# A 16-wide projection spread over four column groups of TensorE, and its expansion fed from four row groups

## The chip, the cores and the metric

The kernel runs on one core of a Trainium2 chip. The core's engines are called PE (TensorE, the matrix engine; its weight loads are listed apart as PEld), ACT (ScalarE), DVE (VectorE), POOL (GpSimd) and SP (SyncE, which here only starts transfers). Each runs its own list of instructions in order, and they wait for one another through counters (semaphores). The metric is the time of one execution on the device, in microseconds; several executions are timed, and their median counts. One further execution was recorded by the hardware profiler.

## What is computed

One decoder layer for 512 prompt tokens and 8 sample tokens, 520 in all, with width 1024, everything in 32-bit floats. The part that matters here is the forget gate of the gated linear attention (GLA) branch. Its logarithm comes from a low-rank pair of products:

```
proj = einsum('btd,dn->btn', hmix, w_in) + b_in
...                                   # alr: 16 columns of proj
la = log_sigmoid((alr @ gla_wa2 + gla_ba)) / 16
...
o, S_new = gla_fn(qh, kh, vh, heads(la), S0)
```

`hmix` is 520 x 1024, the 16 columns of `w_in` give `alr` (520 x 16), and `gla_wa2` (16 x 512) expands it to four heads of 128 channels. The rest of the layer (an RG-LRU branch, the attention itself, a merge, and a mixture of 32 experts) is not touched.

## The kernel before

Activations lie transposed: channels on partitions, tokens along the row. `hT` holds `hmix` as 8 blocks of 128 channels (`KD` = 8) by 520 tokens (`NT`), and most products take the tokens in two halves of 260 (`HALF`). A 32-bit matmul in the program appears in the trace as two instructions on PE and two weight loads.

The order of the work is written out by hand, engine by engine. PE's results go to three PSUM slots of two banks each, used in turn by a fixed list of jobs; `start(job)` waits until the job three places earlier has been read out (`slot_free`), `done` counts the job as finished (`job_done`), and `await_job` on another engine waits for that. ACT's `link` lets an instruction signal and makes ACT wait for that signal before it goes on.

The jobs around the change, in order: the products for the queries and keys (`block_products`, line 1949), then

- `("al", 0)`: the 16-wide projection. For each half and each of the 8 channel blocks one matmul with 16 stationary columns and 260 moving ones (line 1840 through `project`): 16 matmuls.
- ACT line 969 copies the 16 x 520 result with its bias into `al`, and lets PE go on through `al_ready`.
- `("la", 0..3)`: for each head two matmuls (line 2006) with 16 rows of `wa2` (128 columns) as stationary and 260 tokens of `al` as moving. ACT line 976 copies each head (128 x 520, with bias) to `L`; DVE and ACT then build the decays from `L` (line 1442 on).
- `("vs", g)` and `("v", j)`: the values, lines 2015 and 2023, in four column groups and on the full array.

The operands come from the prologue. ACT's queue starts 14 small transfers into `packrows` (lines 868 and 870), one vector to a row or to a part of row `R_MISC`; PE waits for all 14 (`pack_in`), turns `packrows` (line 1854), and ACT copies the result to `fp`, where each vector is a column of per-partition numbers. That is PE's first work, and ACT's SiLU of the conditioning (line 883), which the modulation products need, follows it. POOL's queue starts the transfer of `wa2` (line 745) behind four for the block-diagonal gates, all on `bd_in`, for which PE waits at line 1941.

Of the kernel before, what the change touches and what calls it, by code (L numbers as in the profile page):

```python
# [43 lines left out]
RANK = 16  # L44
TAU = 16.0
# [111 lines left out]
def build(nc, t, outs):  # L157
# [6 lines left out]
    with ExitStack() as ctx:  # L164
# [238 lines left out]
        al_ready = sem("al_ready")  # L403
        nabs_ready = sem("nabs_ready")
# [306 lines left out]
        def _(pool):  # L711
# [33 lines left out]
            pool.dma_start(wa2[0:RANK, :], t["gla_wa2"][0]).then_inc(bd_in, 16)  # L745
# [104 lines left out]
        def _(sc):  # L850
# [18 lines left out]
            for c0, m, src in ((0, 512, t["gla_ba"]), (512, 256, t["gla_norm_g"]), (768, RANK, b_in[:, 5120:5136])):  # L869
                sc.dma_start(packrows[R_MISC:R_MISC + 1, c0:c0 + m], src).then_inc(pack_in, 16)  # L870
# [86 lines left out]
            for s in range(MERGES):  # L957
# [6 lines left out]
                for j in range(2):  # L964
# [4 lines left out]
            link(sc.activation(halves(al[0:RANK, :]), two_halves(("al", 0))[0:RANK], ACT.Identity,  # L969
                               bias=fp[0:RANK, 6, R_MISC:R_MISC + 1]))  # L970
            sc.sem_inc(freed(("al", 0)), 1)
            sc.sem_inc(al_ready, 1)
# [841 lines left out]
        def _(pe):  # L1814
# [35 lines left out]
            pe.wait_ge(pack_in, 16 * 14)  # L1850
# [67 lines left out]
            for g in range(2):  # L1918
# [12 lines left out]
                for c in range(4 * g, 4 * g + 4):  # L1931
                    project(("ry", c), w, (c % 4) * P, P, hT)
                    if c == 4 * g + 3:
                        last_of_tile(("ry", c))
                    if c == 0:
                        pe.wait_ge(bd_in, 16 * 5)
                    pe.wait_ge(xc_ready, c + 1)
                    for job, gate in (("ra", bd[0]), ("ri", bd[1])):
                        out = start((job, c))
                        for h in range(2):  # L1940
                            ins = pe.matmul(out[:, h, 0:HALF], gate[:, c, :], rg["xc"][c % 2][:, h * HALF:(h + 1) * HALF],
                                            start=True, stop=True)
                        done(ins)
                    late_modulation(("ry", c))
# [56 lines left out]
            project(("al", 0), alpha_w, 0, RANK, hT)  # L2001
            pe.wait_ge(al_ready, 1)
            for c in range(HEADS):
                out = start(("la", c))
                for h in range(2):
                    ins = pe.matmul(out[:, h, 0:HALF], wa2[0:RANK, c * P:(c + 1) * P], al[0:RANK, h * HALF:(h + 1) * HALF],
                                    start=True, stop=True)
                done(ins)
# [341 lines left out]
```

## Time and profile before

| | us |
|---|---|
| median of 3 runs | 1284.57 (1283.07 to 1287.01) |
| profiled execution, whole time | 1280.84 |
| its span in the trace | 1279.1 |
| PE busy | 1062.1 (83%) |
| DVE, ACT, POOL busy | 415.8, 286.7, 143.3 |

The span is what the trace covers, from the first instruction to the last; the whole time holds 1.7 us more around it. Busy times of engines overlap. PE matmuls are pipelined, so that one can be listed at 380 ns while the next begins 220 ns after it; what a row of such matmuls costs is the time from its first start to its last end.

### The profile page before, as it was taken

To read this page: it belongs to the slowest core of one execution; us is meant where nothing else is said; L and a number is where in the kernel's file an instruction comes from. 1 tells how busy PE (TensorE), PEld (TensorE's weight loads), DVE (VectorE), ACT (ScalarE), POOL (GpSimd) and SP (SyncE) were. 2 spreads that over 40 slices of the span, in tenths; PEclk is the share of its full clock that TensorE was granted. 3 is DMA by queue.
4 is the path that set the end of the run, shared out by engine and by line. 5 is a ranking of instruction groups with operands and counts; after the bars stand their busy time and mean duration, and the time that the engine had idled before them with its cause. 6 is when DMAs were issued, how large, how long until landed. Compare 5 with 4: busy or idle time off the path is not lost.

```text
span 1279.1 us, 23439 instructions
## 1 busy us (share of the span) xinstructions
PE 1062.1 (83%) x8674; PEld 727.0 (57%) x8675; DVE 415.8 (33%) x734; ACT 286.7 (22%) x524; POOL 143.3 (11%) x294
## 2 busy tenths in 40 slices
PE   5899999999999999999999858788886655565666
PEld 2687878744666788888745734455553322233332
DVE  4416476152454443436565610011110000000006
ACT  2247283050211401100032211112221111111112
POOL 0100000000000000000010032333332111112200
PEclk9899999999999999999999889999998777777877
DMA  9745432301636212334340875999999999999923
GB/s 371 241 149 197 163 125 63 133 1 67 201 113 197 100 66 85 112 132 148 118 169 33 350 290 229 423 425 415 423 422 425 425 423 424 425 425 424 422 105 155
DMA packets 70287, 307.39 MB, mean 240 GB/s; under 512 B 8278, under 2 KB 17703, under 8 KB 52148
## 3 DMA queue, kind: packets, MB, share of 16 engines
q1 hardware_dynamic: 64970, 296.14, 58.7%
q0 software_dynamic: 5152, 10.18, 2.3%
q8 instruction: 42, 0.69, 0.2%
q10 hardware_dynamic: 108, 0.26, 0.1%
q14 instruction: 15, 0.12, 0.0%
HBM read 295.20 MB, written 15.47 MB: 243 GB/s over the span
## 4 chain that ended last, share of the span: by engine, by line
PE 63%; DMA 20%; DVE 5%; issue 5%; SPq 5%; ACT 1%; DVEq 0%; POOL 0%; POOLq 0%; ACTq 0%
DMA mem<-in_we_up 18%; PE ps L1949 17%; PE ps L1840 13%; PE ps L2220 10%; PE ps L2152 4%; PE ps L2023 4%; PE ps L2229 4%; SPq L549 2%; PE ps L2048 1%; PE ps L2322 1%; PE ps L2212 1%; PE ps L1873 1%; DMA mem<-in_state_gla 1%; SPq L563 1%; PE ps L2278 1%
## 5 line engine op out<-in xcount | busy, mean ns | idle before, releaser
L2220 PE MATMUL ps<-mem 128*32 128x256 f32 x3008 | 210.3, 441 | 141.3 <-DMA mem<-in_we_up 107.5
L2220 PEld LDWEIGHTS ps<-mem 128*32 128x32 f32 x3008 | 124.3, 126 | 211.3 <-issue 181.1
L1949 PE MATMUL ps<-mem 128*128 128x260 f32 x1008 | 223.1, 383 | 2.1 <-PE ps L1949 2.1
L1840 PE MATMUL ps<-mem 128*128 128x260 f32 (+1 forms) x928 | 213.7, 388 | 5.0 <-ACTq L949 2.9
L1949 PEld LDWEIGHTS ps<-mem 128*128 128x128 f32 x1008 | 190.7, 190 | 34.0 <-issue 5.0
L1840 PEld LDWEIGHTS ps<-mem 128*128 128x128 f32 (+1 forms) x928 | 172.8, 189 | 42.2 <-issue 10.7
L1761 DVE TENSOR_TENSOR mem<-mem,ps 64x256 f32<-64x256 f32 x47 | 19.9, 423 | 387.2 <-ACT mem L1124 387.2
L2229 PE MATMUL ps<-mem 128*32 128x256 f32 x1504 | 93.2, 387 | 10.5 <-issue 10.1
L822 POOL DMA_INDIRECT pair_scratch<-mem x47 | 47.9, 1019 | 331.3 <-DVE mem L1754 331.3
L1134 ACT ACTIVATE mem<-mem 128x256 f32<-128x256 f32 x47 | 28.2, 600 | 188.7 <-POOL mem L818 188.7
L2229 PEld LDWEIGHTS ps<-mem 128*32 128x32 f32 x1504 | 45.2, 111 | 44.1 <-issue 20.8
L2152 PE MATMUL ps<-mem 128*128 128x512 f32 x128 | 56.8, 598 | 1.8 <-DVEq L1606 1.8
L794 POOL DMA_INDIRECT mem<-hf_scratch,mem x49 | 51.8, 1057 | 41.8 <-POOL mem L832 40.0
L2023 PE MATMUL ps<-mem 128*128 128x512 f32 x128 | 56.0, 598 | 0.0
L1124 ACT ACTIVATE mem<-ps 64x256 f32<-64x256 f32 x47 | 17.7, 376 | 140.2 <-PE ps L2220 138.3
L758 POOL IOTA mem<- 128x4 int32 x1 | 0.1, 138 | 431.3 <-DVEq L1575 431.3
L1754 DVE TENSOR_TENSOR mem<-ps,mem 128x256 f32<-128x256 f32 x47 | 20.0, 425 | 70.2 <-PE ps L2229 70.1
L2023 PEld LDWEIGHTS ps<-mem 128*128 128x128 f32 x128 | 24.4, 192 | 30.6 <-issue 30.6
L2152 PEld LDWEIGHTS ps<-mem 128*128 128x128 f32 x128 | 23.8, 190 | 30.1 <-issue 27.7
L1130 ACT ACTIVATE mem<-ps 128x128 f32<-128x128 f32 x47 | 13.0, 277 | 78.2 <-PE ps L2278 78.2
L2278 PEld LDWEIGHTS ps<-mem 64*128 64x128 f32 x94 | 14.7, 204 | 25.7 <-issue 25.7
L2278 PE MATMUL ps<-mem 64*128 64x64 f32 x94 | 20.7, 301 | 5.9 <-issue 3.9
(334 smaller groups left out, 997.4 us busy)
## 6 DMA issues: line engine op xcount, KB each, us to landing
mem<-in_we_gate SPq DMA_DIRECT2D x32, 2048.0 KB, 25.9
mem<-in_we_up SPq DMA_DIRECT2D x32, 2048.0 KB, 29.9
mem<-in_we_down SPq DMA_DIRECT2D x32, 2048.0 KB, 26.3
mem<-in_w_in SPq DMA_DIRECT2D x14, 2048.0 KB, 8.4
mem<-in_w_mod SPq DMA_DIRECT2D x8, 2048.0 KB, 8.3
mem<-in_w_mod SPq DMA_DIRECT2D x8, 1024.0 KB, 18.6
out<-mem SPq DMA_DIRECT2D x13, 512.0 KB, 5.3
mem<-v_scratch SPq DMA_DIRECT2D x8, 512.0 KB, 4.3
```

The lines of the kernel that those rows point to most:

```text
L549: sp.dma_start(ring[s], t[name][0][:, col:col + 512].rearrange("(k p) n -> p k n", p=P))\
L794: pool.indirect_dma_start(xg[j], None, hf_dram.rearrange("t (q d) -> (t q) d", q=QT), bass.IndirectOffsetOnAxis(ap=gidx[j][:, 0:1], axis=0 ...
L822: pool.indirect_dma_start(pair_dram.rearrange("t (q d) -> (t q) d", q=QT), bass.IndirectOffsetOnAxis(ap=sidx[j][:, 0:1], axis=0), yb[j], N ...
L1134: sc.activation(factor[j], g2q, ACT.Identity, bias=keep_now[j][:, 1:2], scale=keep_now[j][:, 0:1])\
L1754: v.tensor_tensor(yb[j], ps[:, 4 + j, 0:QD], factor[j], ALU.mult).then_inc(y_ready[j], 1)
L1840: ins = pe.matmul(out[0:m, h, 0:HALF], w[:, k, col:col + m], src[:, k, h * HALF:(h + 1) * HALF], start=(k == 0), stop=(k == KD - 1))
L1949: ins = pe.matmul(product_bank(s, b)[:, j, :], lhs[:, k, j * P:(j + 1) * P], rhs[:, k, :], start=(opens and k == 0), stop=(k == 3), skip_g ...
L2023: ins = pe.matmul(out[:, i, :], hT[:, k, at:at + P], w[:, k, :], start=(k == 0), stop=(k == KD - 1))
L2152: ins = pe.matmul(out[0:r, h, :], Z[:, k, i * P:i * P + r], wo[h][:, k, :], start=(k == 0), stop=(k == KD - 1))
L2220: ins = pe.matmul(ps[CAP * q:CAP * q + CAP, 2 + j, 0:QD], xT[j][:, k, :], w[:, k, (q % 2) * QD:(q % 2 + 1) * QD], start=(k == 0), stop=(k ...
L2229: ins = pe.matmul(ps[CAP * q:CAP * q + CAP, 4 + j, 0:QD], acT[j][:, k % 2, k // 2, :], wd[:, k // 2, k % 2, q * QD:(q + 1) * QD], start=(k ...
L2278: ins = pe.transpose(ps[:, 6 + j, c * 64:(c + 1) * 64], act[j][0:64, :].rearrange("s (p c) -> s c p", c=2)[:, c, :], ident[0:64, 0:64])
```

## The change

The 16-wide projection is written as four column groups: the tokens are cut in four quarters of 130 (`PART`), and quarter q has its result on PSUM partitions 32q to 32q+15. For each channel block PE issues four matmuls of 130 columns, one to a group, 32 in all. ACT copies each quarter by an instruction of its own, with a bias that must lie on the same 16 partitions, so that `b_in`'s 16 numbers are loaded into `packrows` four times; `wa2` is loaded four times too, to partitions 32q to 32q+15.

The expansion then takes its stationary and moving operands from row group q for quarter q. For a head, PE issues the quarters 0 and 2 (to the two banks of the slot), and later the quarters 1 and 3. Heads 0, 1 and 2 go first with their first parts, each part counted in `la_half`, then with their second parts, each behind a wait for its first; then head 3 in the same way.

```diff
+PART = NT // 4
...
-            pool.dma_start(wa2[0:RANK, :], t["gla_wa2"][0]).then_inc(bd_in, 16)
+            for q in range(4):
+                pool.dma_start(wa2[32 * q:32 * q + RANK, :], t["gla_wa2"][0]).then_inc(bd_in, 16)
...
-            for c0, m, src in ((0, 512, t["gla_ba"]), (512, 256, t["gla_norm_g"]), (768, RANK, b_in[:, 5120:5136])):
+            for c0, m, src in [(0, 512, t["gla_ba"]), (512, 256, t["gla_norm_g"])] + [
+                    (768 + 32 * q, RANK, b_in[:, 5120:5136]) for q in range(4)]:
                 sc.dma_start(packrows[R_MISC:R_MISC + 1, c0:c0 + m], src).then_inc(pack_in, 16)
...
             await_job(sc, ("al", 0))
-            link(sc.activation(halves(al[0:RANK, :]), two_halves(("al", 0))[0:RANK], ACT.Identity,
-                               bias=fp[0:RANK, 6, R_MISC:R_MISC + 1]))
+            for q in range(4):
+                part = slice(32 * q, 32 * q + RANK)
+                link(sc.activation(al[part, 0:PART], slot_banks(("al", 0))[part, 0, 0:PART], ACT.Identity,
+                                   bias=fp[part, 6, R_MISC:R_MISC + 1]))
+                sc.sem_inc(al_ready, 1)
             sc.sem_inc(freed(("al", 0)), 1)
-            sc.sem_inc(al_ready, 1)
...
-            pe.wait_ge(pack_in, 16 * 14)
+            pe.wait_ge(pack_in, 16 * 17)
...
-                        pe.wait_ge(bd_in, 16 * 5)
+                        pe.wait_ge(bd_in, 16 * 8)
...
-            project(("al", 0), alpha_w, 0, RANK, hT)
-            pe.wait_ge(al_ready, 1)
-            for c in range(HEADS):
-                out = start(("la", c))
+            out = start(("al", 0))
+            for k in range(KD):
+                for q in range(4):
+                    ins = pe.matmul(out[32 * q:32 * q + RANK, 0, 0:PART], alpha_w[:, k, :], hT[:, k, PART * q:PART * q + PART],
+                                    start=(k == 0), stop=(k == KD - 1))
+            done(ins)
+            pe.wait_ge(al_ready, 4)
+            def decay_parts(c, first):
+
+                out = slot_banks(("la", c))
                 for h in range(2):
-                    ins = pe.matmul(out[:, h, 0:HALF], wa2[0:RANK, c * P:(c + 1) * P], al[0:RANK, h * HALF:(h + 1) * HALF],
+                    q = 2 * h + first
+                    part, at_col = slice(32 * q, 32 * q + RANK), PART * first
+                    ins = pe.matmul(out[:, h, at_col:at_col + PART], wa2[part, c * P:(c + 1) * P], al[part, 0:PART],
                                     start=True, stop=True)
-                done(ins)
+                return ins
+
+            for heads in ((0, 1, 2), (3,)):
+                for c in heads:
+                    start(("la", c))
+                    decay_parts(c, 0).then_inc(la_half, 1)
+                for c in heads:
+                    pe.wait_ge(la_half, c + 1)
+                    done(decay_parts(c, 1))
```

On PE, between the products of the keys and the values, the list before is this (each row a matmul of the program with the partitions and columns of its result; x15 is fifteen more alike; in brackets what it waits for):

```order
L1840 MATMUL ps<-mem 16x260 [waits product_done,small_in,slot_free2,c_taken,c11_taken]
L1840 MATMUL ps<-mem 16x260 x15
L2006 MATMUL ps<-mem 128x260 [waits slot_free0,al_ready]
L2006 MATMUL ps<-mem 128x260
L2006 MATMUL ps<-mem 128x260 [waits slot_free1]
L2006 MATMUL ps<-mem 128x260
L2006 MATMUL ps<-mem 128x260 [waits slot_free2]
L2006 MATMUL ps<-mem 128x260
L2006 MATMUL ps<-mem 128x260 [waits slot_free0]
L2006 MATMUL ps<-mem 128x260
L2015 MATMUL ps<-mem 8x128 [waits slot_free1,w_in_slot1]
```

The 16 projection matmuls are followed by two to a head, and the first of the values' matmuls needs the slot of head 1.

In the same place on PE, the changed kernel's list, from the last rows of the projection to the first of the values; the three first parts of heads 0 to 2 (two rows each) stand ahead of the first row with `la_half`:

```order
L2010 MATMUL ps<-mem 16x130 x31
L2020 MATMUL ps<-mem 128x130 [waits slot_free0,al_ready]
...
L2020 MATMUL ps<-mem 128x130 [waits la_half]
L2020 MATMUL ps<-mem 128x130
...
L2020 MATMUL ps<-mem 128x130 [waits slot_free0]
L2020 MATMUL ps<-mem 128x130
L2020 MATMUL ps<-mem 128x130 [waits la_half]
L2020 MATMUL ps<-mem 128x130
L2037 MATMUL ps<-mem 8x128 [waits slot_free1,w_in_slot1]
```

Head 3 (the row with `slot_free0`, its slot being that of head 0) now stands last and in two pieces with a wait between them; the values' first matmul stands right behind.

On ACT, at the start of the program, the transfers of its queue in the changed kernel:

```order
L871 DMA mem<-in_b_in 2x1024
L874 DMA mem<-in_gla_ba 1x512
L874 DMA mem<-in_gla_norm_g 1x256
L874 DMA mem<-in_b_in 1x16 x4
L875 DMA mem<-in_b_mod 1x6144
L876 ACT_TABLE_LOAD
```

The row with x4 was a single one; what stands behind it on ACT's queue, `b_mod` and the first table load, is moved back by three transfers.

## Rows read from the trace of the kernel before

**Rows 1.** Chain that ended last, 190 to 330 us: start, duration, engine and line.

```profile
246.42 7.19 PE ps L1840 x32
253.63 0.69 ACT mem L969
...
254.48 3.77 PE ps L2006 x16
258.25 3.01 PE ps L2015 x64
...
289.74 1.93 PE ps L2015 x64
```

**Rows 2.** Timeline, 246 to 262 us: start, duration, engine, line, count, [idle before <-releaser].

```profile
254.48 3.36 PEld L2006 LDWEIGHTS ps<-mem 16*128 16x128 f32 x16 [1.39 <-ACTq L972]
...
255.72 1.51 ACT L976 ACTIVATE mem<-ps,mem 128x520 f32<-128x520 f32 x2 [1.41 <-PE ps L2006]
...
259.09 2.33 DVE L1442 SCALAR_TENSOR_TENSOR mem<-mem 128x2080 f32<-128x2080 f32 x1 [12.03 <-ACT mem L976]
```

**Rows 3.** Groups by line and form, ACT: count | busy us, mean ns | idle before.

```profile
L889 ACT ACTIVATE mem<-ps 9x128 f32<-9x128 f32 x32 | 8.6, 267 | 6.7 <-PE ps L1875 6.1
L965 ACT ACTIVATE mem<-ps,mem 128x260 f32<-128x260 f32 x4 | 1.7, 474 | 17.5 <-PE ps L1949 17.5
...
L976 ACT ACTIVATE mem<-ps,mem 128x520 f32<-128x520 f32 x4 | 2.8, 694 | 1.9 <-PE ps L2006 1.8
```

**Rows 4.** Timeline, 84 to 86 us, ACT: two linked copies.

```profile
84.19 1.51 ACT L947 ACTIVATE mem<-ps,mem 128x520 f32<-128x520 f32 x2
```

**Rows 5.** Timeline, 341.6 to 342.6 us, PE: two column groups side by side.

```profile
341.69 0.65 PE L2066 MATMUL ps<-mem 64*64 64x256 f32 x4
```

**Rows 6.** Groups by line and form, PEld: weight loads.

```profile
L1949 PEld LDWEIGHTS ps<-mem 128*128 128x128 f32 x1008 | 190.7, 190 | 34.0 <-issue 5.0
...
L2006 PEld LDWEIGHTS ps<-mem 16*128 16x128 f32 x16 | 2.9, 185 | 1.9 <-ACTq L972 1.4
```

**Rows 7.** Chain that ended last, 640 to 700 us.

```profile
678.14 1.71 PE ps L2131 x16
```

**Rows 8.** Timeline, start to 62 us: ACT's and POOL's queues, and PE.

```profile
6.42 0.28 ACTq L870 DMA_DIRECT2D mem<-in_b_in  x1
...
15.37 1.10 PE L1854 MATMUL ps<-mem 57*128 57x57 f32 x8 [15.37 <-DMA mem<-in_b_in]
...
24.21 1.90 PE L1889 MATMUL ps<-mem 128*9 128x512 f32 x8
...
27.35 1.05 PE L1889 MATMUL ps<-mem 128*9 128x512 f32 x8
...
28.92 5.34 PE L1889 MATMUL ps<-mem 128*9 128x512 f32 x48
...
39.59 0.55 POOL L745 DMA_DIRECT2D mem<-in_gla_wa  x1
...
56.03 1.94 PE L1873 MATMUL ps<-mem 128*9 128x128 f32 x64 [0.61 <-DMA mem<-in_w_mod]
```

**Rows 9.** DMA queues, 13 to 15 us: ACT's queue: packets, MB, share.

```profile
q10 hardware_dynamic: 7, 0.00, 0.6%
```

**Rows 10.** Instructions on `in_gla_wa`: its transfer, from issue to landing.

```profile
DMA to landing us min/median/max: 6.5/6.5/6.5
```

**Rows 11.** Timeline, 77 to 84 us, PE: the first products that wait for `bd_in`.

```profile
81.76 1.92 PE L1941 MATMUL ps<-mem 128*128 128x260 f32 x8
```

**Rows 12.** Stretches: busy us of PE, PEld, DVE, ACT, POOL; granted clock; DMA share, GB/s.

```profile
188.30:190.31 2.01, 0.00 (x1) 0.00 (x1) 1.76 (x5) 1.82 (x3) 0.00 (x0) 1.00 0.31 72
...
190.76:194.17 3.41, 3.41 (x20) 2.26 (x22) 2.55 (x5) 2.19 (x3) 0.00 (x0) 0.53 1.03 395
```

**Rows 13.** Stretches of the same view, later.

```profile
258.90:262.30 3.40, 3.40 (x48) 2.13 (x39) 2.33 (x1) 2.16 (x3) 0.00 (x0) 0.51 0.02 5
```

**Rows 14.** Timeline, 288 to 320 us, DVE: the last step of the decay chain.

```profile
290.12 2.29 DVE L1487 TENSOR_TENSOR mem<-mem 128x2048 f32<-128x2048 f32 x1 [0.24 <-DVE mem L1462]
```

More of the change, by code:

```diff
@@ L403, in build @@
         al_ready = sem("al_ready")
+        la_half = sem("la_half")
         nabs_ready = sem("nabs_ready")
```

## The prediction

> **What bounds the kernel now.** I read the chain of waits first, because it says whose work the end depends on. Around the change it is PE alone, link after link [rows 1]: the projection at 246.42, 7.19 us, ACT's copy at 253.63, the expansion at 254.48, and the values from 258.25 on. Nothing that PE does here hides behind other work, so what the two products and the copy between them become is passed on to all that follows. From the start of the projection to that of the values it is 258.25 - 246.42 = 11.83 us. Later stages, down to the transfers of expert weights that end the chain, are started by PE's progress, so I expect a shift here to arrive at the end whole.
>
> Then I asked what these 11.83 us consist of: 8.06 from the first projection matmul to the first of the expansion (7.19 of matmuls and 0.87 for the copy and its signals), and 3.77 from there to the values. The number of instructions shows what a matmul costs: 32 of 260 columns in 7.19 us, some 0.22 each, whether it has 128 stationary columns or 16.
>
> Last I looked at the start of the program, since the change also adds three transfers there. PE's first work waits 15.37 us for the last of the small transfers on ACT's queue [rows 8]; and at 56.03 PE waits 0.61 us for a weight tile of the modulation, which comes at its own pace from SP's queue [rows 8]. So PE's prologue has 0.61 us to spare, and no more.
>
> **The projection.** 32 matmuls of the program, 64 instructions of 130 columns. The values' first products have the same form, four column groups: 64 instructions of 128 columns in 1.93 us [rows 1], at full clock. 1.93 x 130 / 128 = 1.96. That is 5.2 us less than 7.19. If the groups did not run side by side it would be 64 x 0.11 = 7.0, no gain; the row of 1.93 speaks plainly against that.
>
> **The copy.** One of 16 x 520 (0.69 us) becomes four of 16 x 130, each linked to the next. Copies with a bias took 0.474 us for 260 columns and 0.694 for 520 [rows 3]: 0.22 for 260 columns, so 0.474 - 0.11 = 0.36 for 130. A link costs 0.12: two linked copies of 0.694 took 1.51 [rows 4]. 4 x 0.36 + 3 x 0.12 = 1.80, against 0.69: 1.1 us more, all of it on the path, since PE waits for all four. From below, the copies of 128 columns without a bias took 0.267 [rows 3]: 4 x 0.27 + 0.36 - 0.69 = 0.75 more.
>
> **The expansion.** 16 instructions of 260 columns become 32 of 130. The trace has no two row groups at work at once, so this cost has two ends.
>
> Side by side, the nearest row is two column groups: four instructions of 256 columns in 0.65 us [rows 5], of which two follow one another (0.22 + 0.43 for the last to finish). Then a head's part, two matmuls or four instructions of half the columns, costs 0.22. Three first parts take 0.66 and about 0.1 for the first start; head 0's second part ends issuing at 0.98. ACT starts 0.3 later (before, the first head was issued by 255.36 and its copy began at 255.72 [rows 2]), takes 0.69 [rows 3], and PE sees the slot free at 2.07. Head 3's first part, 0.3 with its start, its completion, another 0.3, and its second part, 0.3: the values start at about 3.05. That is 0.7 less than 3.77. Most of it is waiting, for ACT and for PE's own results.
>
> One after the other, a part costs 0.44, head 0 is done at 1.86, its slot free at 2.95, and the values start at 4.25: 0.5 more than 3.77.
>
> I take the first end. Column groups overlap their weight loads as well as their streams in the rows, and row groups read other partitions, which looks no harder. Against it: a weight load for 16 rows took 185 ns and one for 128 rows 190 [rows 6], so that it goes by its 128 columns; and sixteen matmuls with only 36 moving columns took 1.71 us [rows 7], 0.107 each, which the columns do not need: there the load sets the pace. The change doubles the loads, and 32 x 0.107 = 3.4 us would bring the second end even if the streams overlapped.
>
> The Trainium skill (TensorE: Matmul & The Clock Gate, section "LDWEIGHTS (loading the stationary operand)") says the same of one load: its time in ns is the number of columns by 1.2, whatever the rows; by that rule alone the sum would end at 4.25. The same page ("Part 3: Packing small matmuls — row/col tiling") says that a load overlaps matmuls under way only if its row group differs, which is the case here, and would give 3.05; no run shows two row groups yet.
>
> **The clock.** At 258.90 PE's granted clock falls to 0.51, the 1.2 GHz level, until 262.30 [rows 13], after the pause for the copy and the 16-row products; the first value products take 3.01 instead of 1.93 [rows 1]. It also fell after PE stood still for 2.01 us before 190.31 [rows 12]. In the changed kernel the pause is about 2 us instead of 0.9 and the 16-row products are shorter. I leave this loss as it was, at nothing added. The ends: the fall does not come, a gain of about 1.6 (half of 3.4 us), or it lasts for two such stretches, a loss of as much.
>
> **The prologue.** Three more transfers of 64 bytes stand ahead of PE's first work. Issuing one takes ACT 0.28 us [rows 8], 0.84 for three: the lower end. But the last one, issued at 6.42, was waited for until 15.37 [rows 8], and in the two microseconds from 13 to 15 ACT's queue moved seven packets in all [rows 9]. If a transfer of one row is a packet and its completion mark, an estimate, that is 0.57 us each, 1.7 for three, which I take as the nearer row. PE's prologue, ACT's SiLU and the copies move back by as much. The 0.61 us of slack at 56.03 takes its part, 1.1 remain. The range is 0.2 (issue time alone) to 1.7 (no slack in another execution).
>
> **What costs nothing.** The three further transfers of `wa2` on POOL's queue: 39.59 + 4 x 0.55 us of issue [rows 8], landed 6.5 later [rows 10], at 48.3, while PE first waits for them at 81.76 [rows 11]. The mask behind them on POOL, 1.65 us later, is first used by the decay chain after 259.09 [rows 2]. `b_mod` and the table load behind the three transfers on ACT's queue are needed only after PE's first work, which is later itself. The decay chain starts when `L` is full; ACT's four copies end some 1.4 us after the values start instead of 0.8, and its last step ends at 292.41 [rows 14], when PE has only begun the second group of value products (289.74 plus 1.93 [rows 1]). The cover is some 27 us.
>
> **The sum.** -5.2 (projection) + 1.1 (copies) - 0.7 (expansion) + 1.1 (prologue) = -3.7; against the profiled execution's 1280.84 that is 1277.1. The runs' median lies 3.7 higher, at 1284.57, and the runs spread over 3.9; the change acts on it as on the profile: 1280.9.
>
> **The rivals.**
>
> *Loads one at a time.* The expansion costs 0.5 more instead of 0.7 less: -2.5, 1282.1. For it: the paces of rows 6 and 7. Against it: two column groups' loads overlap.
>
> *The prologue's delay is absorbed.* It costs 0.2 instead of 1.1, through a shorter stretch of low clock at the first projections or landings that follow the issue: -4.6, 1280.0. For it: the transfers are tiny. Against it: seven packets in 2 us.
>
> *The clock is low for longer.* -3.7 + 1.6 = -2.1, 1282.5. For it: the longer pause, as before 190.31. Against it: fewer 16-row instructions.
>
> *Slower.* The modulation steps of the prologue run at the slow rate for longer. Eight instructions took 1.90 us at 24.21 and 1.05 at 27.35, and 48 more then took 5.34 [rows 8]. If PE's later start leaves all 48 at the rate of 24.21, they take 6 x 1.90 = 11.4, 6.1 more: -3.7 + 6.1 = +2.4, 1287.0. It decides from 30 of the 48 on, since 30 / 48 x 6.1 = 3.8. For it: they start in a later part of the same ramp. Against it: the fast rate came three microseconds after the first of these steps began.
>
> *The column groups do not overlap.* 7.0 instead of 1.96 for the projection, +5.0 on the sum, 1285.9; rows 1 leave it 2 in 100.
>
> **How the numbers follow.** Forecast 0.47 (1280.9, own range 1279.7 to 1282.1), loads one at a time 0.20, absorbed 0.13, clock 0.13, slower 0.05, no overlap 0.02. 0.3% is 3.9 us, about what a measurement of this kernel tells from no change. The forecast lies just inside it: four tenths of its chance (0.19), most of the absorbed case (0.11) and a little of two others (0.05) give 0.35 for faster; slower keeps 0.04; 0.61 lies between. The range, 1278.8 to 1284.4, holds the first four cases with the ends of their terms.
>
> **What would show it.** In the changed profile: PE's first work at about 17.1 and no wait at 56; the projection in 2.0 us; four copies in 1.8; from the first matmul of the expansion to the values 3.0 (side by side, the starts in pairs) or 4.2; the clock's low stretch after the expansion as long as before. I am wrong if PE's first work starts before 16.3, if PE waits again for the modulation's tile, if the expansion takes over 4, or if what is gained by the values is lost before the expert weights stream.

## The result and the profile after

| | before | after |
|---|---|---|
| median | 1283.40 us (1280.93 to 1287.51, 20 runs) | 1279.34 us (1274.67 to 1284.04, 20 runs) |
| profiled execution, whole time | 1280.84 us | 1279.53 us |

The ratio after to before is 0.9958 [0.9947, 0.9969] (in brackets its 95% interval), a second measurement of the same kernel gave 0.9970 [0.9953, 0.9986]. The change made the kernel faster by 0.3 to 0.4%: 4.1 us between the medians of the first measurement, 3.7 in the second, 5.4 by the first ratio. The prediction had 3.7 and put it just inside 0.3%.

The chain that ended last, from 245 us on (start, duration, engine and line), answers to [rows 1]:

```profile
246.29 2.00 PE ps L2010 x64
248.31 0.37 ACT mem L975
...
250.21 3.05 PE ps L2020 x28
253.26 0.04 issue
253.30 0.80 PE ps L2020 x4
254.10 3.53 PE ps L2037 x64
...
285.61 1.93 PE ps L2037 x64
```

The projection went from 7.19 us to 2.00. The expansion did not become shorter: 250.21 to 254.10 is 3.9, where it was 3.77 [rows 1]. The timeline of the same place (start, duration, engine, line, count, [idle before <-releaser]) answers to [rows 2]:

```profile
248.31 1.80 ACT L975 ACTIVATE mem<-ps,mem 16x130 f32<-16x130 f32 x4 [12.07 <-PE ps L2010]
...
250.21 3.89 PE L2020 MATMUL ps<-mem 16*128 16x130 f32 x32 [1.96 <-ACTq L977]
...
254.03 3.60 PE L2037 MATMUL ps<-mem 128*8 128x128 f32 x64
254.15 0.69 ACT L982 ACTIVATE mem<-ps,mem 128x520 f32<-128x520 f32 x1 [0.60 <-PE ps L2020]
```

PE waits 1.96 us for the four copies, and the first group of value products takes 3.60 where it took 3.01. What lies behind both is the clock. Three stretches (busy us of PE, PEld, DVE, ACT, POOL; granted clock; DMA share, GB/s), to be read against [rows 13]:

```profile
247.50:250.50 3.00, 1.04 (x32) 0.76 (x25) 0.00 (x0) 1.45 (x4) 0.00 (x0) 1.00 0.92 332
251.10:257.90 6.80, 6.73 (x89) 4.66 (x85) 2.33 (x1) 4.38 (x6) 0.00 (x0) 0.52 0.52 200
333.00:339.80 6.80, 6.80 (x18) 4.90 (x17) 4.51 (x11) 0.00 (x0) 0.00 (x0) 0.52 0.61 185
```

The clock falls to its 1.2 GHz level at 250.8 us, 0.6 us after the expansion begins, and stays there for 6.8 us, nearly all of the second stretch. Before, it fell behind the expansion, for 3.4. It falls again at 332.7, which the first profile of before did not show; that place, in the timeline of PE, is behind a pause of 2.00 us ahead of the first sample product:

```profile
330.81 0.64 PE L2101 MATMUL ps<-mem 128*32 128x256 f32 x8 [2.00 <-DVEq L1542]
...
331.99 3.15 PE L2070 MATMUL ps<-mem 64*128 64x256 f32 x8
335.06 5.95 PE L1846 MATMUL ps<-mem 128*128 128x260 f32 x16
```

The same pause and the same products in the first profile of before, without a fall:

```profile
334.89 0.64 PE L2079 MATMUL ps<-mem 128*32 128x256 f32 x8 [1.94 <-DVEq L1536]
...
337.99 3.77 PE L1840 MATMUL ps<-mem 128*128 128x260 f32 x16
```

So this execution is only 1.3 us shorter than the profiled one of before, though 4.0 us (43.32 less 39.32) are gained from the projection's start to the second group of value products. At the first matmul of the experts, the stage that ends the program, 1.0 us of the gain is left (741.87 against 742.85). That stage takes as long as before, 535.9 us against 536.2, but by two differences that cancel. PE at the fourth and fifth group of expert products, at the last that waits for weights, and at its last long pause, before and then after ("issue" is time in which PE waited for nothing that the profile shows):

```profile
779.18 3.66 PE L2220 MATMUL ps<-mem 128*32 128x256 f32 x64 [1.77 <-issue]
...
786.96 3.66 PE L2220 MATMUL ps<-mem 128*32 128x256 f32 x64 [1.50 <-issue]
...
1216.12 6.21 PE L2220 MATMUL ps<-mem 128*32 128x256 f32 x64 [7.72 <-DMA mem<-in_we_up]
...
1233.53 3.64 PE L2229 MATMUL ps<-mem 128*32 128x256 f32 x32 [8.47 <-issue]
```

```profile
778.73 3.66 PE L2242 MATMUL ps<-mem 128*32 128x256 f32 x64 [0.91 <-issue]
...
788.89 5.35 PE L2242 MATMUL ps<-mem 128*32 128x256 f32 x64 [1.66 <-issue]
...
1219.26 5.75 PE L2242 MATMUL ps<-mem 128*32 128x256 f32 x64 [8.18 <-DMA mem<-in_we_up]
...
1233.69 3.64 PE L2251 MATMUL ps<-mem 128*32 128x256 f32 x32 [5.99 <-issue]
```

The changed kernel begins the fourth group 0.5 us earlier and the fifth 1.9 later, and there the granted clock falls once more, at 790.1 for 3.4 us (5.35 us instead of 3.66). Its last such group begins 3.1 us later than before; from there to the end of the span (1277.8 and 1279.1 us) it needs 58.5 us instead of 63.0.

Last the start of the program, against [rows 8]:

```profile
17.50 1.10 PE L1860 MATMUL ps<-mem 57*128 57x57 f32 x8 [17.50 <-DMA mem<-in_b_in]
...
25.95 1.05 PE L1895 MATMUL ps<-mem 128*9 128x512 f32 x8
...
29.52 5.34 PE L1895 MATMUL ps<-mem 128*9 128x512 f32 x48
...
56.59 0.63 PE L1879 MATMUL ps<-mem 128*9 128x128 f32 x16 [1.47 <-DMA mem<-in_w_mod]
```

PE's first work begins 2.13 us later, but the first modulation product only 0.56 later, and PE waits 1.47 us for its tile there, more than the 0.61 of before.

### The profile page after: what moved, and what is told of

Its sections match the earlier page's. It is cut to its first block, busy times and chain, and to the rows that moved or that the text cites. A ratio compares the mean times of both kernels' runs of the same rounds, so it can differ in the third digit from the quotient of the medians.

```text
span 1277.8 us, 23547 instructions
## 1 busy us (share of the span) xinstructions
PE 1058.3 (83%) x8722; PEld 727.6 (57%) x8723; DVE 416.1 (33%) x734; ACT 287.2 (22%) x527; POOL 144.7 (11%) x297
## 4 chain that ended last, share of the span: by engine, by line
PE 63%; DMA 19%; DVE 6%; issue 6%; SPq 5%; ACT 2%; DVEq 0%; POOL 0%; POOLq 0%; ACTq 0%
DMA mem<-in_we_up 17%; PE ps L1955 17%; PE ps L1846 13%; PE ps L2242 10%; PE ps L2174 4%; PE ps L2045 4%; PE ps L2251 4%; SPq L551 2%; PE ps L2070 1%; PE ps L2234 1%; PE ps L2344 1%; DMA mem<-in_state_gla 1%; SPq L565 1%; PE ps L2300 1%; DMA mem<-in_w_mod 1%
## 5 line engine op out<-in xcount | busy, mean ns | idle before, releaser
L2242 PE MATMUL ps<-mem 128*32 128x256 f32 x3008 | 215.5, 449 | 137.4 <-DMA mem<-in_we_up 104.0
L2242 PEld LDWEIGHTS ps<-mem 128*32 128x32 f32 x3008 | 128.1, 129 | 208.6 <-issue 178.9
L1955 PE MATMUL ps<-mem 128*128 128x260 f32 x1008 | 223.1, 383 | 3.0 <-PE ps L1955 2.1
L1846 PE MATMUL ps<-mem 128*128 128x260 f32 x896 | 207.8, 390 | 4.6 <-ACTq L953 2.9
L1955 PEld LDWEIGHTS ps<-mem 128*128 128x128 f32 x1008 | 190.7, 190 | 35.0 <-issue 5.9
L1846 PEld LDWEIGHTS ps<-mem 128*128 128x128 f32 x896 | 170.7, 193 | 38.5 <-issue 10.2
L2251 PE MATMUL ps<-mem 128*32 128x256 f32 x1504 | 93.0, 387 | 7.3 <-issue 6.7
L2251 PEld LDWEIGHTS ps<-mem 128*32 128x32 f32 x1504 | 45.0, 111 | 41.0 <-issue 17.6
L2045 PEld LDWEIGHTS ps<-mem 128*128 128x128 f32 x128 | 24.2, 190 | 30.3 <-issue 30.3
L2174 PEld LDWEIGHTS ps<-mem 128*128 128x128 f32 x128 | 23.8, 190 | 30.1 <-issue 27.7
L2234 PE MATMUL ps<-mem 128*128 128x128 f32 x96 | 20.9, 300 | 6.9 <-issue 4.1
```

Source lines behind the costliest of these rows:

```text
L1846: ins = pe.matmul(out[0:m, h, 0:HALF], w[:, k, col:col + m], src[:, k, h * HALF:(h + 1) * HALF], start=(k == 0), stop=(k == KD - 1))
L1955: ins = pe.matmul(product_bank(s, b)[:, j, :], lhs[:, k, j * P:(j + 1) * P], rhs[:, k, :], start=(opens and k == 0), stop=(k == 3), skip_g ...
L2045: ins = pe.matmul(out[:, i, :], hT[:, k, at:at + P], w[:, k, :], start=(k == 0), stop=(k == KD - 1))
L2174: ins = pe.matmul(out[0:r, h, :], Z[:, k, i * P:i * P + r], wo[h][:, k, :], start=(k == 0), stop=(k == KD - 1))
L2234: ins = pe.transpose(ps[:, j, c * P:(c + 1) * P], xg[j][:, c * P:(c + 1) * P], ident[:])
L2242: ins = pe.matmul(ps[CAP * q:CAP * q + CAP, 2 + j, 0:QD], xT[j][:, k, :], w[:, k, (q % 2) * QD:(q % 2 + 1) * QD], start=(k == 0), stop=(k ...
```

## The experiments

Each time is a median beside the kernel before on the same chip (its medians were 1283.3 to 1284.4); the ratio is to that kernel.

**The parts apart.** Only the transfers:

```diff
-            pool.dma_start(wa2[0:RANK, :], t["gla_wa2"][0]).then_inc(bd_in, 16)
+            for q in range(4):
+                pool.dma_start(wa2[32 * q:32 * q + RANK, :], t["gla_wa2"][0]).then_inc(bd_in, 16)
...
+                    (768 + 32 * q, RANK, b_in[:, 5120:5136]) for q in range(4)]:
```

> The kernel before with only the six added transfers (three more rows of bias on ACT's queue, waited for by PE's first work, and three more loads of wa2 on POOL's). Prediction's theory: PE's first work moves from 15.4 to about 17.1-17.5 us and all but 0.6 us of that is passed on: +1.1 us against before (+0.2 to +1.7), ratio 1.0009. Rival (the modulation's tile and the ramp of the clock set the pace of the prologue, so that the delay is absorbed): PE's first work moves as far, but the first projections reach the tile's landing before it comes, and the time is within 0.3 us of before, ratio 1.000.

1283.89 us, ratio 1.0007 [0.9994, 1.0021]. Its start of the program, the same two places:

```profile
17.29 1.10 PE L1856 MATMUL ps<-mem 57*128 57x57 f32 x8 [17.29 <-DMA mem<-in_b_in]
...
56.84 1.94 PE L1875 MATMUL ps<-mem 128*9 128x128 f32 x64
```

PE's first work is 1.92 us late, the modulation 0.81, and PE no longer waits for its tile there. The time doesn't decide: the interval, -0.8 to +2.7 us, holds both the 1.1 us of the prediction and nothing. Only the projection in column groups, without more transfers, all copies going to partitions 0 to 15, and the expansion as it was:

```diff
+                link(sc.activation(al[0:RANK, PART * q:PART * q + PART], slot_banks(("al", 0))[32 * q:32 * q + RANK, 0, 0:PART],
+                                   ACT.Identity, bias=fp[0:RANK, 6, R_MISC:R_MISC + 1]))
```

> The kernel before with the projection in four column groups, but none of the added transfers: ACT copies each quarter to partitions 0 to 15, so that the expansion stays as it was (16 instructions of 260 columns from one row group). Prediction's terms: projection -5.2, copies +1.1, expansion 0, prologue 0: -4.1 us, ratio 0.9968. Rival (the gain of 5.4 us that was measured is the shorter window alone, the expansion adding nothing): -5.4, the same as the changed kernel, ratio 0.9958. If the row groups of the expansion are what made the gain larger, this stays a us or more behind the changed kernel.

1281.31 us, 0.9973 [0.9956, 0.9990]. The timeline of PE:

```profile
246.23 1.97 PE L2006 MATMUL ps<-mem 128*16 128x130 f32 x64 [0.41 <-PE ps L1951]
250.16 5.82 PE L2013 MATMUL ps<-mem 16*128 16x260 f32 x16 [1.96 <-ACTq L973]
255.91 3.18 PE L2022 MATMUL ps<-mem 128*8 128x128 f32 x64
```

By the medians (3.1 us of 3.7 to 4.1) the column groups alone bring most of it, though the intervals overlap. Here the clock fell at 251.7, 1.5 us after the expansion began, and the old expansion takes 5.82 us where the new one, with the clock low for even more of it, took 3.89. So the row groups are worth some 1.9 us when the clock is low, and 0.8 at full clock: 3.77 [rows 1] against 2.96 from first start to last end (250.39 to 253.35) in the run with the filled pause below.

The change with the two loops of the projection exchanged, so that each column group is finished before the next begins:

```diff
-            for k in range(KD):
-                for q in range(4):
+            for q in range(4):
+                for k in range(KD):
```

> The changed kernel with the two loops of the projection exchanged (all eight channel blocks of one column group, then the next group), so that neighbours in PE's queue share a group and can't run side by side. Theory (the side-by-side groups are worth 5.0 us): the projection takes 64 x 0.11 = 7.0 us instead of 1.97, and the kernel is as slow as before or 1 us slower, ratio 1.000 to 1.001. Rival (half the groups still overlap, since PE reaches ahead in its queue): 3.5 us, ratio 0.998.

1282.97 us, 1.0001 [0.9985, 1.0016].

```profile
247.32 5.97 PE L2010 MATMUL ps<-mem 128*16 128x130 f32 x64 [0.41 <-PE ps L1955]
255.23 1.50 PE L2020 MATMUL ps<-mem 16*128 16x130 f32 x24 [1.94 <-ACTq L977]
```

The same 64 instructions take 5.97 us instead of 1.97, and the change is worth nothing. PE's list is otherwise the same, so the gain is the overlap of the column groups.

**The prologue.** The change with the four copies of the bias fetched by one transfer that reads its source four times, and 14 completions awaited:

```diff
-                    (768 + 32 * q, RANK, b_in[:, 5120:5136]) for q in range(4)]:
+            sc.dma_start(packrows[R_MISC:R_MISC + 1, 768:768 + 4 * 32].rearrange("o (q j) -> o q j", j=32)[:, :, 0:RANK],
+                         b_in[:, 5120:5136].rearrange("o (q j) -> o q j", q=1).to_broadcast([1, 4, RANK])).then_inc(pack_in, 16)
```

> The changed kernel, but with the four copies of the bias loaded by one transfer whose source is repeated, so that PE's first work waits for 14 transfers again. Prediction's theory (the delay of the prologue costs 1.1): PE's first work back towards 15.4 us and 1.1 us less than the changed kernel, ratio to before about 0.9950. Rival (the delay is absorbed): as the changed kernel, ratio 0.9958, though PE's first work starts earlier.

1282.83 us, 0.9988 [0.9970, 1.0006].

```profile
15.71 1.10 PE L1861 MATMUL ps<-mem 57*128 57x57 f32 x8 [15.71 <-DMA mem<-in_b_in]
...
57.16 2.78 PE L1880 MATMUL ps<-mem 128*9 128x128 f32 x64 [3.44 <-DMA mem<-in_w_mod]
```

The delay of the first work is gone, and nothing is gained: PE waits 3.44 us for the modulation's tile instead. That tile sets the time here, and in the two later versions with one transfer (waits of 1.66 and 3.86 us). The other way round, the kernel before with six more transfers of 64 bytes in place of three:

```diff
+                    (768 + RANK * q, RANK, b_in[:, 5120:5136]) for q in range(7)]:
...
+            pe.wait_ge(pack_in, 16 * 20)
```

> The kernel before with six further 64-byte transfers (to unused columns of the same row) on ACT's queue ahead of PE's first work, twice what the change adds there. PE's first work at 15.4 + 6 x 0.57 to 0.7 = 18.8 to 19.6 us. Prediction's theory (0.61 us of slack, the rest is passed on): +2.8 to +3.6 us, ratio 1.0022 to 1.0028. Rival (slack of some 2 us): +1.4 to +2.2, ratio 1.0011 to 1.0017. If the tile's own landing moves with the transfers, PE still waits at the first modulation product.

1285.66 us, 1.0005 [0.9986, 1.0025]. In its profile the first work begins at 19.55 and the modulation at 59.45, 3.4 us late and without a wait; six exceed the slack, three nearly fit in it. How much of this reaches the end the ratio doesn't tell (its interval is -1.8 to +3.2 us).

**The change again**, unaltered:

> The changed kernel itself, unaltered, once more, on the chip and in the rounds of the three others of this call. If the first measurement (0.9958, 5.4 us) was the size of the effect, it comes again within its interval, 0.9947 to 0.9969. If the sum of the prediction (-3.7 us) is the size and the first ratio lay at the end of its spread, 0.9968 to 0.9975.

1279.81 us, 0.9970 [0.9953, 0.9986]. That is the size of the prediction's sum rather than of the first ratio, but the interval holds both. The clock falls in the same two places, at 251.7 and 333.6, for 6.8 us each.

**Fewer waits.** ACT and DVE share the four copies, and the first parts of the heads start after one copy of each; the two engines also share the heads' read-out, head 3 gets PSUM banks of its own, and the bias comes by one transfer. Three of the places, for the banks, ACT and DVE:

```diff
-            s = 2 * (INDEX[job] % 3)
+            s = 6 if job == ("la", 3) else 2 * (INDEX[job] % 3)
...
-            for q in range(4):
+            for q in (0, 1):
...
+            for q in (2, 3):
+                lane = slice(32 * q, 32 * q + RANK)
+                link(v.tensor_scalar_add(al[lane, 0:PART], slot_banks(("al", 0))[lane, 0, 0:PART],
+                                         fp[lane, 6, R_MISC:R_MISC + 1]))
```

> The changed kernel with the waits of the window shortened: ACT copies the quarters 0 and 1 of the projection while DVE copies 2 and 3, the first parts start after one copy each, head 3's result lies in the fourth pair of banks instead of waiting for head 0's slot, the heads are read out by DVE and ACT in turn, and the bias comes by one transfer. Copies as in the prediction (0.36 each): the expansion starts 0.6 us after the projection instead of 1.96, and the values 2.3 us after that instead of 3.8: -2.8 us against the changed kernel at the same clock, ratio to before 0.993 to 0.995. Rival (what is gained is lost again to the clock, which falls whatever the pause): -1 us at most, 0.995 to 0.997.

1275.92 us, 0.9927 [0.9904, 0.9951]. PE, then DVE:

```profile
249.78 1.94 PE L2035 MATMUL ps<-mem 16*128 16x130 f32 x32 [0.65 <-ACTq L979]
252.12 3.07 PE L2054 MATMUL ps<-mem 128*8 128x128 f32 x64 [0.41 <-ACT mem L983]
```

```profile
249.26 0.35 DVE L1448 TENSOR_SCALAR mem<-ps,mem 16x130 f32<-16x130 f32 x1 [1.46 <-PE ps L2023]
249.77 0.36 DVE L1448 TENSOR_SCALAR mem<-ps,mem 16x130 f32<-16x130 f32 x1
```

The pause is 0.65 us instead of 1.96 and the expansion 2.34 to the values: 2.8 us saved on the path beside the changed kernel. The clock still fell, at 252.7 for 3.4 us, in the value products, and at 331.2 for 6.8.

**The pause filled.** The changed kernel, with eight matmuls whose result nobody uses issued while PE waits for the copies:

```diff
             done(ins)
+            pe.wait_ge(c_taken, 2 * MERGES)
+            for _ in range(8):
+                pe.matmul(ps[:, 7, 0:P], ident[:], ident[:], start=True, stop=True)
             pe.wait_ge(al_ready, 4)
```

> The changed kernel with eight matmuls of 128 x 128 into an unused bank while PE waits for ACT's four copies (they add work, no result uses them). Theory (the clock falls in the expansion because PE stands still for 1.96 us before it, and that makes the expansion 3.8 us instead of the 3.05 at full clock and the first value products 3.6 instead of 1.9): the granted clock stays at 1 through the expansion, 2 us less than the changed kernel. Rival (the 16-row products themselves bring the clock down, as in the kernel before): the fall comes later, after the expansion, and the time is as the changed kernel's, within 1 us.

1274.04 us, 0.9921 [0.9894, 0.9949]; and once more, on another chip:

> The changed kernel with its first pause filled by eight matmuls of the identity, once more, unaltered from the earlier run of it. Theory A (filling that pause also saves what the clock loses later): no fall at 252 and none at 333, ratio 0.992 again. Theory B (the lack of the later fall was chance): the fall at 333 is there in this profile, and the ratio is 0.994.

1271.21 us, 0.9897 [0.9880, 0.9914]. PE in the second of them, and the clock of two stretches:

```profile
248.36 2.05 PE L2015 MATMUL ps<-mem 128*128 128x128 f32 x16
250.39 1.50 PE L2023 MATMUL ps<-mem 16*128 16x130 f32 x24
252.30 1.05 PE L2023 MATMUL ps<-mem 16*128 16x130 f32 x8 [0.41 <-ACT mem L982]
253.28 1.93 PE L2040 MATMUL ps<-mem 128*8 128x128 f32 x64
```

```profile
246.40:253.20 6.80, 6.26 (x112) 5.48 (x112) 0.67 (x2) 3.10 (x7) 0.00 (x0) 1.00 0.90 320
253.20:260.00 6.80, 6.80 (x80) 3.87 (x77) 2.33 (x1) 5.54 (x6) 0.00 (x0) 1.00 0.17 68
```

No fall; the expansion takes 2.89 us and the values' first products 1.93. In neither profile did the clock fall at 333. The same matmuls in the later pause only:

```diff
+                if n == 0:
+                    for _ in range(8):
+                        pe.matmul(ps[:, 6, 0:P], ident[:], ident[:], start=True, stop=True)
                 pe.wait_ge(st_ready, n + 1)
```

> The changed kernel with eight matmuls of the identity, whose result nobody uses, in the later pause of PE at 329 us (2.0 us, before the first sample product), behind which the clock was low for 6.8 us in two profiles of the changed kernel. Theory A (that pause brings the second fall, in most executions): the clock stays up from 330 to 340, some 3.4 us less than the changed kernel, 1276, ratio to the kernel before near 0.9935. Theory B (the fall comes for another reason, or only in some executions): the same low stretch, or the same time as the changed kernel, 0.996 to 0.997.

1273.97 us, 0.9930 [0.9913, 0.9946]; no fall at 333 in its profile, that at 254.1 remains.

**Is it the change's clock, or the kernel's?** The kernel before with four such matmuls between projection and expansion, and then with the eight of the later pause as well:

```diff
             project(("al", 0), alpha_w, 0, RANK, hT)
+            pe.wait_ge(c_taken, 2 * MERGES)
+            for _ in range(4):
+                pe.matmul(ps[:, 7, 0:P], ident[:], ident[:], start=True, stop=True)
             pe.wait_ge(al_ready, 1)
```

> The kernel before with four 128 x 128 matmuls of the identity, whose result nobody uses, issued between the projection and the expansion, where PE otherwise stands still for 1.39 us. Asked: is the gain of the filled pause a thing of the changed kernel, or of the pause? Theory A (the pause and the 16-row products behind it bring the clock's fall): the fall at 259 goes, the expansion stays near 3.8 us and the values' first products take 1.95 instead of 3.0; some 1 to 1.5 us gained, ratio 0.999. Theory B (the 16-row and 16-column matmuls alone bring the fall, the pause adds nothing): the fall stays where it was, ratio 1.000.

> The kernel before with four matmuls of the identity in the pause at 253 us and eight in that at 329, whose result nobody uses. Theory A (the clock is lost at both pauses in many executions): as fast as with the first filled, or 1 to 3 us faster: 1275 to 1278, ratio 0.994 to 0.996. Theory B (the added matmuls work in another way, as through the level of the clock later on): the same as with the first alone, 0.9956, and the same low stretches in the profile.

1277.96 us, 0.9956 [0.9942, 0.9970], and 1278.47 us, 0.9955 [0.9936, 0.9973]. Four matmuls that compute nothing gave the old kernel as much as the change did, and eight more in the later pause added nothing. Their profiles don't show the gain where it was expected. Two further profiles of the first of these:

> The kernel before with its first pause filled, once more, for a profile. Theory A (the filled pause keeps the clock up in most executions, and the earlier profile was one of the others): no low stretch near 257 to 260, the values' first products in 1.95 us, from the projection to the second group of value products 41.6 us instead of 43.3. Theory B (the saving lies in the stage of the expert weights): the low stretch of 3.4 to 6.8 us is there, and the stage behind 743 us takes 530 to 533 us instead of 536.

> The same kernel again. As for the run ahead of it; the stage behind 743 us has taken 535.6 to 536.5 us in three profiles of the kernel before.

PE in one of them, and the clock:

```profile
253.13 1.16 PE L2004 MATMUL ps<-mem 128*128 128x128 f32 x8
254.22 4.46 PE L2009 MATMUL ps<-mem 16*128 16x260 f32 x16
258.60 3.60 PE L2018 MATMUL ps<-mem 128*8 128x128 f32 x64
```

```profile
257.50:264.30 6.80, 6.80 (x70) 3.69 (x70) 2.33 (x1) 4.68 (x5) 0.00 (x0) 0.52 0.01 2
```

All four profiles of the old kernel with a filled pause have the fall at 257 to 260, during or behind the old expansion. What three of them save lies in the experts' stage, 532.5 to 532.8 us from its first matmul to the end instead of 535.6 to 536.4, and there behind the last group that waits for weights: 58.3 to 58.9 us instead of 62.6 to 63.0. Some 2 us of this are PE's last long pause, 6.3 to 6.5 us instead of 8.4 to 8.7; in the first of them:

```profile
1231.98 3.58 PE L2232 MATMUL ps<-mem 128*32 128x256 f32 x32 [6.27 <-issue]
```

That pause goes with the length of PE's list. It is 8.3 to 8.8 us in all five profiles of kernels with as many instructions on PE as before (8674), and 6.0 to 6.5 in all fifteen with more, the version with the column groups alone among them, to which no unused matmul was added. So the old kernel may have gained by a longer list and not by a filled pause; the run that would tell, with the four matmuls added at another place, is missing. Nor does the list fix the whole stage: the two profiles of the filled changed kernel, with the same instructions, have 537.2 and 531.3.

Two more profiles of the kernel before itself:

> The kernel before, unaltered, for another profile of it. Theory A (its executions lose the clock more often than the first profile shows, in the pauses at 253 and 329): a low stretch of 6.8 us instead of 3.4 near 255, or one near 330 to 340 which the first profile lacks, and a time of 1283 to 1286. Theory B (the difference between its profile and its median lies in the stream of the expert weights): the same stretches up to 743 us, and the difference behind it.

> The kernel before once more. As for the run ahead of it; the two together with the first profile tell whether the places of the low stretches repeat.

1285.76 and 1280.79 us. The second has the same low stretch at 259 as the first profile, and none near 333. The longer one has the clock low from 256.9 and from 338.8, 6.8 us each; PE at the later place:

```profile
337.52 0.64 PE L2079 MATMUL ps<-mem 128*32 128x256 f32 x8 [2.17 <-DVEq L1536]
...
338.70 3.70 PE L2048 MATMUL ps<-mem 64*128 64x256 f32 x8
342.34 5.39 PE L1840 MATMUL ps<-mem 128*128 128x260 f32 x16
```

So the second fall occurs in the old kernel too. Whether the change makes it more frequent is open: where no pause is filled, it stands in two of five profiles with the old projection and in five of six with the new one. And the first profile was of a short execution, 3.7 us below the median of the first three runs and 2.6 below that of the twenty. What the change is worth with neither pause left open:

> The changed kernel with eight matmuls in each of the two pauses. By the prediction's own terms at full clock the change is worth 5.2 - 1.1 + 0.9 = 5.0 us less the prologue (0 to 1.1): so 4 to 5 us less than the kernel before with both pauses filled. If the clock takes nothing in either, that difference appears whole; if the change gained through the clock (a shorter time of 16-row products), it is less than 4. Ratio to the kernel before near 0.990.

1270.95 us, 0.9899 [0.9878, 0.9921]: 7.5 us less than the old kernel with both filled, more than the 4 to 5 expected. From the projection to the second group of value products the profiles have 36.72 against 45.05 us: the old expansion loses the clock even behind a filled pause, the short one does not (none of three profiles).

**A faster version.** The shared copies, with two matmuls in what is left of the pause and eight in the later one:

> The version with the four copies shared by two engines and head 3 in banks of its own, with two matmuls of the identity in its remaining pause of 0.65 us and eight in the later one at 329 us. If the clock's two falls are what is left to gain, none shows from 250 to 345, and it takes about 3 us less than the version it is made from: 1273, ratio 0.990. If that version's short pause no longer brings a fall by itself, only the later one counts: 0.991 to 0.992. Slower than 0.9927 would mean that the added matmuls cost more than the clock gives back.

1269.71 us, 0.9887 [0.9869, 0.9904], the fastest of all, at full clock in both places.

```profile
251.00:257.80 6.80, 6.39 (x131) 5.09 (x122) 4.46 (x5) 3.28 (x5) 0.00 (x0) 1.00 1.00 376
329.00:335.80 6.80, 6.80 (x44) 5.32 (x43) 4.26 (x10) 2.34 (x7) 0.00 (x0) 1.00 0.53 157
```

## Why the prediction was right, and where it was wrong

The time, 1280.9 us against 1279.34, was in the range; the forecast of no change beyond 0.3% was wrong, and faster, at 0.35, came.

**The prologue is the step that failed**: "The 0.61 us of slack at 56.03 takes its part, 1.1 remain." The delay was 2.1 us, more than the 1.7 predicted, yet about 0.5 remained: the first modulation products began at 56.83 on average in eight profiles with the three transfers (56.11 to 57.64), and at 56.35 in eight without (56.03 to 56.79). The slack of 0.61 was that of one execution: in the eight without the transfers PE waits 0.28 to 2.66 us for the tile, 1.24 on average, and in five of the eight with them it doesn't wait. In the profiled pair the rows show who took the delay. The second fast group of modulation steps began at 27.95, where its counterpart began at 27.35 [rows 8], but the first of them, at 25.95, now took 1.05 us instead of 1.90; the first large projection, which begins 0.60 us later, took 15.90 us instead of 16.79; and the tile at 56, whose transfer was issued 0.5 us later, came later itself. I had taken its landing as fixed and forecast "no wait at 56", where PE waited 1.47 in this pair; the one-transfer version, which removes the delay and gains nothing, shows that the tile can end the stretch. The rival "absorbed" was nearer. With 0.5 in place of 1.1 the sum would have been -4.3, on the other side of the 3.9 that decided between "no change" and "faster". These are means of profiles with a spread of their own; the times of the runs with only the transfers, or with one, are too wide to show 0.5 or 1.1. The rival "slower" had nothing to rest on: the 48 modulation steps took 5.34 us again.

**The projection**: 1.96 predicted, 1.97 measured; **the copies**: 1.80 and 1.80. From the projection's first matmul to the expansion's it is 3.92 us instead of 8.06: -4.1, as in the sum. The exchanged loops show that the overlap alone does this.

**The expansion**: "the values start at about 3.05"; measured 3.82, so that the term -0.7 came as nothing in this profile (3.52 in the second). The mechanism was right and the clock spoiled the size of this term: in the trace the matmuls of a pair start 7 ns apart, and the pairs 0.11 us apart at full clock, 0.21 behind the fall; without the pause the whole takes 2.89. "Loads one at a time" (4.25) is out. The row of 24 matmuls in 1.50 us is 0.06 each. The Trainium skill (TensorE: Matmul & The Clock Gate, section "Part 3: Packing small matmuls — row/col tiling") lets a load overlap where its row group differs, and the trace agrees: a pair's two loads fit into 0.11 us, where one load of 128 columns would take 0.107 by itself, an estimate from the same page's section "LDWEIGHTS (loading the stationary operand)".

**The clock**: "I leave this loss as it was". In the profile of after it was longer, 6.8 us instead of 3.4, as the rival had it, and it began within the expansion. But a further execution of before has 6.8 us at that place too. From the projection's start to the second group of value products before has 43.3, 45.0 and 43.3 us in three profiles, after 39.3 and 39.8: -4.3 between the means, where the terms of that stretch had -4.8. So clock and expansion together gave back 0.5, and the prologue's miss went the other way: by the profiles the sum is -4.3 + 0.5 = -3.8, by the two pairs of medians -4.1 and -3.7. The first ratio reads 5.4 (its interval 4.0 to 6.8); what it has beyond the others is not explained.

**What lies behind**: "I expect a shift here to arrive at the end whole". In the profiles it does not. From the second group of value products to the first expert matmul after takes 456.3 and 457.4 us, before 453.1, 456.3 and 453.4: with the second fall, 2.5 more between the means. In the experts' stage after takes 477.4 and 478.5 us up to the last group that waits for weights, before 472.9 to 473.5, and gets as much back behind it, 58.5 and 57.5 instead of 62.6 to 63.0. None of this was in the sum, and the prediction's own sign of being wrong, a gain lost before the expert weights stream, shows in the profiled pair. That the sum of the first two stretches meets the medians is therefore in part luck. What doesn't hang on it is the gain by the overlap: with the loops exchanged, and the same list otherwise, 3.2 us more between medians of the same chip.

**The profile against the median**: "the change acts on it as on the profile". What such a difference can be made of, a longer execution of before shows, 4.9 us above the first profile: low stretches that the first lacks, 6.8 us instead of 3.4 at 257, and another 6.8 at 339. The second of these fell into both profiles of after, and so those of the first comparison differ by 1.3 us only. The Trainium skill (the same page, section "What's actually happening") says that the number of matmuls at the slow clock varies from run to run of the same kernel; the profiles of before at 1280.84 and 1285.76 agree, with 3.4 and 13.7 us of low clock in these places.

**The chances**: "The forecast lies just inside it". A sum 0.2 us from the bound, with terms that missed by 0.6, is an even choice; 0.35 against 0.61 leaned on the one side without a row for it.

## What to carry to other kernels

A product with few stationary columns was worth cutting into column groups here, and one with few rows into row groups, but the loop over the groups must be the inner one: the same 64 instructions took 1.97 us one way and 5.97 the other. Then look at the wait that the cut leaves: here four small copies held PE for 1.96 us, and sharing them between two engines was worth about as much again as the change (0.9927 against 0.9970). Filling the wait with matmuls that nobody uses was worth more (0.9921 and 0.9897), and the clock stayed up; but it also lengthens PE's list, which here went with a shorter pause at the end. A delay ahead of a wait is to be followed to what ends that wait, since this may move with it.

## What was not expected of the hardware

Four matmuls of the identity in a pause of 1.39 us took 5.3 us off the median of the old kernel on one chip and, with eight more later, 5.8 on another, while the profiles still show the low clock at 257 to 260 us and, in three of the four, a saving of 3 to 4 us only in the last stage. The time is measured; that it comes from the filled pause is not shown. What the traces show is PE's last long pause, some 970 us behind the added matmuls: 8.3 to 8.8 us in every profile with the list of before, 6.0 to 6.5 in every one with a longer list.

The granted clock repeats neither from execution to execution nor from kernel to kernel: at the pause at 329 us, 1.9 to 3.0 us long, it fell in one profile of before of three, and in both of after.
